# A feed-forward pass with its first period written out: ScalarE's copies, the sigmoids and GpSimd's sums in another order

### What does this kernel compute?

```python
D_MODEL, D_FF = 1024, 2816

def swiglu_ffn(x, g, w_in, w_out):
    h = rms_norm(x, g)
    gate, up = jnp.split(h @ w_in, 2, axis=-1)
    return (jax.nn.silu(gate) * up) @ w_out

def trunk_layer(x, pe, mixer, ffn1, mix_g, merge_w, ffn2, ple):
    x = x + 0.5 * swiglu_ffn(x, *ffn1)
    ...
    x = x + 0.5 * swiglu_ffn(x, *ffn2)
    ...
```

### What does the change do?

The first period of a pass gets code of its own on ScalarE and VectorE; the loop behind it runs one period less. ScalarE copies the first partial sum before the plain group's hidden values, the second and third between them, and then the two output weight halves; the four sigmoids come before the weight copies of the next pair. VectorE adds two quarters of the gate pair ahead of the low part of the first output weights, and the third quarter behind it. GpSimd waits for three gate products before its first Strassen sums of the pass.

```diff
-            def plain_hidden_hi(e):
-                for n in range(4):
+            def plain_hidden_hi(e, part):
+                for n in part:
                     act.wait_ge(psum_free, e + n + 1)
                     act.activation(plain_quarter(hid2_hi, n), plain_quarter(prod2, n), ACT.Copy).then_inc(hid2_hi_done, 1)
...
+                def first_period(number, group, e, tiles=()):
+                    sq = At(strassen_pair(2 * group, number))
+                    group, e = At(group), At(e)
+                    copy_step(sq, e, 0)
+                    plain_hidden_hi(e.base - E_PLAIN, (0, 1))
+                    copy_step(sq, e, 1)
+                    copy_step(sq, e, 2)
+                    plain_hidden_hi(e.base - E_PLAIN, (2, 3))
+                    for j in range(2):
+                        out_hi(act, group - 1, number, j)
+                    for n in range(4):
+                        gate_sigmoid(group, sq, e, n)
+                    for m in tiles:
+                        half_square(number, m)
+                    for n in range(4):
+                        block_hi(act, group.times(2) + 1, number, group, 1, n)
+                    second_half(number, group, e)
...
-                    plain_hidden_hi(e + 4)
+                    first_period(number, group + PLAIN, e + E_HEAD, () if t else (0, 1))
                     if t == 0:
-                        for i in range(LOOP):
...
+                        for i in range(1, LOOP):
...
+                        with act.Fori(0, LOOP - 1) as i:
+                            period(number, At(group + PLAIN + 1, 1, i), At(e + E_HEAD + E_PERIOD, E_PERIOD, i))
...
+                def first_period(t, number, group, e):
+                    group, e = At(group), At(e)
+                    sgroup = group - PLAIN * (number + 1)
+                    quarters(sgroup.times(2), e, gate2, (0, 1))
+                    out_lo(dve, group - 1, 0)
+                    quarters(sgroup.times(2), e, gate2, (2,))
+                    gate_products(group, sgroup, e)
+                    out_lo(dve, group - 1, 1)
+                    rest_of_period(t, number, group, e)
...
                     pool.wait_ge(combined, 4 * strassen_pair((group + PLAIN).times(2), number).base + 4)
+                    pool.wait_ge(gated, 3 * (group - PLAIN * number).base + 3)
```

More of the change, by code:

```diff
@@ L1252, in ffn @@
             def ffn(stage):
+                def first_period(number, group, e, tiles=()):
[15 more added lines that the diff above has]
+                    second_half(number, group, e)
                 def period(number, group, e, tiles=()):
                     q = group.times(2)
-                    sq, e1 = strassen_pair(q, number), e + E_PAIR + E_OUT
+                    sq = strassen_pair(q, number)
                     out_hi(act, group - 1, number, 0)
@@ L1267, in period, with second_half @@
                         block_hi(act, q + 1, number, group, 1, n)
+                    second_half(number, group, e)
+                def second_half(number, group, e):
+                    q = group.times(2)
+                    sq, e1 = strassen_pair(q, number), e + E_PAIR + E_OUT
                     block_hi(act, q + 2, number, group + 1, 0, 0)
@@ L1290, in ffn @@
                         difference_hi(number, operand)
-                    plain_hidden_hi(e + 4)
+                    first_period(number, group + PLAIN, e + E_HEAD, () if t else (0, 1))
                     if t == 0:
-                        for i in range(LOOP):
-                            period(number, At(group + PLAIN + i), At(e + E_HEAD + E_PERIOD * i), (0, 1) if i == 0 else
-                                   (i + 1,) if i + 1 < KD else ())
-                    else:
-                        with act.Fori(0, LOOP) as i:
-                            period(number, At(group + PLAIN, 1, i), At(e + E_HEAD, E_PERIOD, i))
+                        for i in range(1, LOOP):
+                            period(number, At(group + PLAIN + i), At(e + E_HEAD + E_PERIOD * i), (i + 1,) if i + 1 < KD else ())
+                    else:
+                        with act.Fori(0, LOOP - 1) as i:
+                            period(number, At(group + PLAIN + 1, 1, i), At(e + E_HEAD + E_PERIOD, E_PERIOD, i))
                     last, el = group + FF_GROUPS - 1, e + E_LAST
@@ L1706, in ffn @@
             def ffn(stage):
+                def first_period(t, number, group, e):
[7 more added lines that the diff above has]
+                    rest_of_period(t, number, group, e)
                 def period(t, number, group, e):
-                    q = group.times(2)
                     out_lo(dve, group - 1, 0)
@@ L1711, in period, with rest_of_period @@
                     out_lo(dve, group - 1, 1)
+                    rest_of_period(t, number, group, e)
+                def rest_of_period(t, number, group, e):
+                    q = group.times(2)
                     for n in range(16):
@@ L1738, in ffn @@
                         difference_lo(number, operand)
-                    with dve.Fori(0, LOOP) as i:
-                        period(t, number, At(group + PLAIN, 1, i), At(e + E_HEAD, E_PERIOD, i))
+                    first_period(t, number, group + PLAIN, e + E_HEAD)
+                    with dve.Fori(0, LOOP - 1) as i:
+                        period(t, number, At(group + PLAIN + 1, 1, i), At(e + E_HEAD + E_PERIOD, E_PERIOD, i))
                     last, el = group + FF_GROUPS - 1, e + E_LAST
```

### What does the profiler show before the change?

How to read it: one execution, slowest core, us unless ns; L and a number is a source line. 1 busy time by engine, 2 the same in 40 slices (tenths; PEclk the granted TensorE clock), 3 DMA queues, 4 the chain that set the end, 5 groups by cost and what they waited for, 6 DMA issues and landing times.

```text
span 2527.7 us, 46849 instructions
## 1 busy us (share of the span) xinstructions
PE 2484.9 (98%) x17978; PEld 2348.9 (93%) x17978; DVE 1685.2 (67%) x3117; ACT 1086.1 (43%) x2080; POOL 781.1 (31%) x628
## 2 busy tenths in 40 slices
PE   8999999999999999999999999999999999999999
PEld 8999999999998788888789989899999999999999
DVE  7777778777778776555443434587777887767774
ACT  5444444444345675556411111254444344444541
POOL 1555532545434000111100000135555135554320
PEclk9999999999999999999999999999999999999999
DMA  5222222222224111222121111123222222223212
GB/s 184 101 89 96 101 98 73 98 101 92 92 77 150 46 57 35 78 69 66 45 95 45 42 37 47 60 75 101 92 101 101 84 76 101 101 93 108 77 34 96
DMA packets 62137, 209.41 MB, mean 83 GB/s; under 512 B 8000, under 2 KB 10856, under 8 KB 61824
## 3 DMA queue, kind: packets, MB, share of 16 engines
q1 hardware_dynamic: 61696, 206.64, 23.7%
q10 hardware_dynamic: 256, 0.08, 0.0%
HBM read 192.11 MB, written 16.15 MB: 82 GB/s over the span
## 4 chain that ended last, share of the span: by engine, by line
PE 89%; DVE 7%; ACT 1%; issue 1%; DMA 1%; SPq 0%; DVEq 0%; ACTq 0%
PE psum L711 69%; PE psum L957 7%; PE psum L1121 5%; PE psum L987 2%; PE psum L1030 2%; PE psum L1006 2%; DVE h_lo L1556 1%; PE psum L1048 1%; DVE gate_lo L628 1%; ACT probs L1403 1%; DMA gate_raw<-w_units 1%; DVE probs L1847 0%; DMA other_raw<-w_units 0%; DVE probs L1876 0%; DVE x L1692 0%
## 5 line engine op out<-in xcount | busy, mean ns | idle before, releaser
L711 PE MATMUL psum<-hid_hi,w_hi 128*128 128x272 f32 (+2 forms) x1536 | 452.2, 294 | 3.1 <-DVE x L1692 1.8
L711 PE MATMUL psum<-hid_lo,w_hi 128*128 128x272 f32 (+2 forms) x1536 | 451.8, 294 | 0.0
L711 PE MATMUL psum<-hid_hi,w_lo 128*128 128x272 f32 (+2 forms) x1536 | 451.3, 294 | 0.0
L711 PE MATMUL psum<-h_hi,gate_hi 128*128 128x272 f32 x1216 | 356.8, 293 | 16.9 <-ACT steps L1210 14.9
L711 PE MATMUL psum<-h_hi,gate_lo 128*128 128x272 f32 x1216 | 355.0, 292 | 0.0
L711 PE MATMUL psum<-h_hi,other_hi 128*128 128x272 f32 x1216 | 352.3, 290 | 2.2 <-DVE prod L1648 1.6
L711 PE MATMUL psum<-h_lo,gate_hi 128*128 128x272 f32 x1216 | 353.4, 291 | 0.0
L711 PE MATMUL psum<-h_hi,other_lo 128*128 128x272 f32 x1216 | 351.5, 289 | 0.0
L711 PE MATMUL psum<-h_lo,other_hi 128*128 128x272 f32 x1216 | 350.3, 288 | 0.0
L1692 DVE SCALAR_TENSOR_TENSOR x<-psum,x 128x272 f32<-128x272 f32 x736 | 289.9, 431 | 49.2 <-PE psum L711 48.4
L2093 POOL TENSOR_TENSOR hid_lo<-prod,hid_hi 128x272 fp32r<-128x272 f32 x160 | 163.7, 1054 | 502.2 <-ACT hid_hi L1229 322.8
(11 more groups left out here) (232 smaller groups left out, 5464.0 us busy)
## 6 DMA issues: line engine op xcount, KB each, us to landing
w_raw<-w_units SPq DMA_DIRECT2D x149, 512.0 KB, 3.3
gate_raw<-w_units SPq DMA_DIRECT2D x88, 512.0 KB, 4.0
other_raw<-w_units SPq DMA_DIRECT2D x88, 512.0 KB, 4.0
x<-x_t SPq DMA_DIRECT2D x16, 272.0 KB, 6.7
x_saved<-x SPq DMA_DIRECT2D x8, 544.0 KB, 6.8
x<-x_saved SPq DMA_DIRECT2D x8, 544.0 KB, 8.4
f_keys<-f_cumulative SPq DMA_DIRECT2D x4, 1024.0 KB, 6.1
y_out<-x SPq DMA_DIRECT2D x7, 544.0 KB, 5.8
```

Source lines behind the costliest of these rows:

```text
L711: mm = pe.matmul(out, w, m, start=first and n == 0, stop=last and n == 2, skip_group_check=onto)
```

### How long did it take before?

| | before |
|---|---|
| time, median of 3 runs | 2530.07 us (2525.93 to 2530.45) |
| the profiled execution: time, span | 2529.47 us, 2527.7 us |
| TensorE busy | 2484.9 us (98%) |
| VectorE busy | 1685.2 us (67%) |
| ScalarE busy | 1086.1 us (43%) |
| GpSimd busy | 781.1 us (31%) |
| chain that ended last | PE 89%, DVE 7%, ACT 1% |
| granted TensorE clock, mean | 0.995 |

### What happened to the run time?

New time over old: 0.9936, so faster.

| | before | after |
|---|---|---|
| time, median | 2529.22 us (4 runs, 2525.93 to 2530.45) | 2513.61 us (4 runs, 2511.96 to 2515.53) |
| ratio after/before | | 0.9936, 95% interval 0.9924 to 0.9948 |
| profiled execution: time, span | 2529.47, 2527.7 us | 2515.53, 2513.7 us |
| granted TensorE clock, mean | 0.995 | 0.998 |

The kernel is faster by 0.64%, 15.6 us between the medians. Run again beside one of the experiments it took 2511.24 us against 2528.25 us before, ratio 0.9932 (0.9919 to 0.9946).

What follows compares the result with a forecast made beforehand. TensorE was taken to bound the kernel, busy 98% of the span. About 12.5 us of waiting plus 7.5 us of clock made 20, less 1 us a pass left about 16: 2514 us, 8 times in 10 between 2507 and 2521.

Steps and rivals of the forecast that it cites:

- The idle time: At the four feed-forward pass starts, TensorE's wait for ScalarE's copy of a partial sum shrinks: about 12.5 of 13.9 us won.
- nearly all: In the passes after the first, nearly all of the waits of 2.7, 3.7 and 2.7 us goes.
- The clock: Behind the four waits, TensorE's granted clock no longer drops: 7.5 us more; a gap of 1 us or less keeps it.
- The late sums: GpSimd's sums end some 4 us later against TensorE, hold VectorE's next weight split, may stall TensorE 1 us a pass.
- 20 less 4: Over the four passes: 20 us won, less a possible TensorE stall of 1 us a pass, leaves about 16 us.
- The way to a slower kernel: Late sums hold VectorE, additions fill PSUM's banks, TensorE loses over 5 us a pass more: 2534 us; slower had chance 0.03.

### Why was the prediction right?

The main cause, outright: TensorE no longer waits at the start of each feed-forward pass for ScalarE's copy of a partial sum (13.8 us in four waits before; 2.4 us in two waits for VectorE's split of weights after), and its granted clock is no longer halved behind those waits. With everything new except the copies' place the kernel took 2530.9 us, no gain; with the new order of ScalarE's copies alone it took 2517.3 us; the change took 2513.6 us, against medians of 2528 to 2530 us before.

Point by point:

- **The idle time.** The prediction had about 12.5 us of the 13.9 us of waiting go (13.8 unrounded), with VectorE's low part of the third weight block as what TensorE then waits for in the first pass, which leaves a gap of about 1.1 us. That was the releaser after the change, with a gap of 1.12 us, and with 1.25 us in the third pass as well, where "nearly all" had been expected to go: 11.4 us won. In a second trace of the same kernel the gap of the third pass was only 0.29 us.
- **The clock.** The prediction had 7.5 us for it (its parts, 2.9 and three times 1.6, come to 7.7), and a gap of 1 us or less leaving the clock alone. Before, the four first pairs ran at 0.50 and 0.73; 0.62 and 0.81; 0.70 and 0.88; 0.50 and 0.94 of full clock in windows of 3 to 4.3 us behind the wait, together 8.1 us lost (each window's length times what is missing to 1). After the change the clock is 1.00 there, also behind the gaps of 1.1 and 1.2 us. The sum for both, 20 us, is what the trace shows from ScalarE's last operand copies to the end of the first pair: 70.3 us in the four passes before, 50.3 after (11.4 and 8.1 make 19.5 of them). The clock's part is not a fixed one, though: in the kernel with late copies it fell after two of four such waits.
- **The late sums.** The prediction took off 1 us a pass, since GpSimd's sums end later and hold VectorE's next weight split. That split waited 0.84 us for them in the first pass and 0.96 us in the second; the stretch up to the next pair's first copy grew by 0.50 to 0.67 us a pass, 2.3 us in all and not 4. The steps to this price were off. The sums were to end some 4 us later against TensorE; in the first pass they ended 2.4 us before the pair's last sigmoid began and 6.5 us after it with the change, 9.0 us later. They were to run at 2.16 us each beside VectorE's additions. Beside the additions they took 1.29 to 1.30 us, and the 2.16 us before and after was that of a sum across VectorE's low part of a weight block (lines below the list). And GpSimd's wait is only a part of the 2.3 us: with the copies and that wait, but VectorE's work and the sigmoids in the old order, the same stretch grew by 0.6 us in all.
- **The net.** 20.0 less 2.3 is 17.7 us; the profiled spans differ by 14.0 us, the medians by 15.6, on another chip by 17.0. The 3.7 us between the 17.7 us and the profiled spans lie elsewhere: 0.6 us before the first pass, where TensorE's waits for the operand `sq_a` came to 1.8 us in place of 1.0 (0.7 in the second trace), and 0.9, 1.1, 0.1 and 1.0 us in the rest of the four passes and what follows them, which are not explained here. So it is partly luck that 20 less 4 comes within half a microsecond of the 15.6 us between the medians: the price was taken too large by 1.7 us, and the losses elsewhere were not in the sum.
- **The way to a slower kernel.** The prediction's was that the late sums hold VectorE until PSUM's banks fill. That way was no danger: TensorE waited 0.2 to 0.4 us a pass for the additions. The danger was the other way round: without GpSimd's wait the kernel took 2528.2 us, as much as before the change.

The sums of the first pass after the change, one across the low part of output weights (L664) and one beside the additions (L1714):

```profile
59.47 1.77 DVE L664 TENSOR_TENSOR w_lo<-w_raw,w_hi 128x1024 fp32r<-128x1024 f32 x1
60.24 2.16 POOL L673 TENSOR_TENSOR other_raw<-other_raw 128x512 f32<-128x512 f32 x1
61.17 1.82 DVE L1714 SCALAR_TENSOR_TENSOR x<-psum,x 128x272 f32<-128x272 f32 x5
62.48 1.30 POOL L675 TENSOR_TENSOR other_raw<-other_raw 128x512 f32<-128x512 f32 x1
```

So the forecast held, but one of its steps said too little: it booked GpSimd's wait as a price alone, by which the change without that wait would have been the faster one. Before the change the sums ended at 61.77 us in the first pass and the gate products began at 63.02, since TensorE's stall had put them off:

```profile
60.48 1.29 POOL L677 TENSOR_TENSOR other_raw<-other_raw 128x512 f32<-128x512 f32 x1
63.02 1.14 DVE L1671 TENSOR_TENSOR gate<-gate,prod 128x272 f32<-128x272 f32 x3
```

Removing the stall moves the products into the sums. With the copies early and the sums free to start, three gate products took 4.04 us in place of 1.14, and TensorE waited 11.3 us in four places for the fourth. Put in beside VectorE's new order, the wait saves some 15 us (2528.2 against 2513.6 us), its own price already taken off. With VectorE's order left as it was, it saves less: 2517.3 us without it, and 2513.9 with it on another chip (0.9954 and 0.9941 of the kernel before on each; the intervals overlap).

### What carries over to other kernels?

When a stall is taken away, look at what it had kept apart. Work on two engines that share something may have missed each other only because of the stall, so list what will now run at the same moment before counting the gain. And a stall of TensorE of 2.7 us or more is worth looking at twice: read the granted clock behind it, since here the half clock cost 8.1 us on top of the 13.8 us of waiting.

### What did the runs show of the hardware?

VectorE's elementwise operations with two SBUF inputs slow down beside GpSimd's: the 128x272 product took 0.43 us alone and, in the kernel without GpSimd's wait, 1.18 to 1.52 us beside GpSimd's sums, while the sum of a quarter, with one of its two inputs in PSUM (L1670), took 0.42 us in the middle of a GpSimd sum. GpSimd's sum took 1.29 us alone, 1.34 to 1.36 us beside the products and 2.16 us across VectorE's low part of the weights. The Trainium skill, page "SBUF — State Buffer", section "Who interferes with whom", says that a VectorE instruction with two SBUF inputs contends with a GpSimd instruction that reads SBUF, and that one with at most one SBUF input, outside VectorE's two-port modes, does not. The trace agrees: 1.18 to 1.52 us for the first kind, 0.42 us for the second.

The half clock did not follow from the length of the wait alone. Before the change it came after waits of 2.7 us; with the late copies it stayed away after waits of 2.8 and 3.6 us, and without GpSimd's wait it came after two of four waits of 2.7 to 2.9 us. Nor did its length follow: behind those two waits, 2.75 us each, the clock was 0.57 over a window of 4 us and 0.51 over one of 7. It never came behind the gaps of 1.9 us or less at these places.
